# A weight stream in strict order of use: the first eight halves of the down weights are fetched behind the last half of the up weights

## The edit

One list: all eight down halves are issued behind up half 23 (q = 65), that is in the order in which they are used. The two copies of the residual rows to `res2`, which stand ahead of down half 0, move with them, and so does SP's wait for `r32_ok`. Buffers, semaphores, the arithmetic and every wait of the other engines are as they were.

```diff
 AHEAD = 8
 HALVES = 2 * G_DN + KF // 2
-AHEAD_AFTER = [2 * G_UP + j for j in (8, 8, 10, 12, 14, 17, 20, 23)]
+AHEAD_AFTER = [2 * G_DN - 1] * AHEAD
```

## The computation

```python
def conv_glu_ffn(xn, w_up, conv_ffn, w_down):     # w_up 1024 x 5632, w_down 2816 x 1024
    h = causal_dwconv(xn @ w_up, conv_ffn)        # 3 taps along the tokens
    gate, up = jnp.split(h, 2, axis=-1)
    return (jax.nn.silu(gate) * up) @ w_down

h = h + hybrid_mixer(rmsnorm(h, norm1_g[l]), ...)
h = h + conv_glu_ffn(rmsnorm(h, norm2_g[l]), w_up[l], conv_ffn[l], w_down[l])
return rmsnorm(h, norm_f)
```

## Where the time went without the edit

| | us |
|---|---|
| median of 3 runs (lowest to highest) | 412.56 (411.07 to 414.63) |
| the profiled execution: its time | 410.18 |
| its span on the slowest core, core 5 | 408.4 |
| spans of the other cores | 402.7 to 407.9 |

### Profiler output for the unedited kernel

How to read it: one execution, slowest core, us unless ns; L and a number is a source line. 1 busy time by engine, 2 the same in 40 slices (tenths; PEclk the granted TensorE clock), 3 DMA queues, 4 the chain that set the end, 5 groups by cost and what they waited for, 6 DMA issues and landing times.

```text
span 408.4 us, 5860 instructions; the slowest of 8 cores (402.7 to 408.4 us)
## 1 busy us (share of the span) xinstructions
PE 372.9 (91%) x2163; PEld 250.4 (61%) x2163; DVE 245.1 (60%) x540; ACT 162.7 (40%) x333; POOL 128.9 (32%) x118
## 2 busy tenths in 40 slices
PE   7799999688999999989999899999899998767993
PEld 3585888477888897867888778854443332222330
DVE  1678899996457554897749967364861044044343
ACT  2823634432362435765775666513330010100101
POOL 0020013135654254687996678400000000000000
PEclk9899999999999999999999999999999999898997
DMA  6993623033343132686449775698799999999500
GB/s 162 360 330 123 217 95 103 0 104 103 104 146 109 55 105 83 229 294 220 128 183 254 262 252 185 205 319 283 260 322 340 327 346 340 316 340 352 217 1 26
DMA packets 13625, 83.71 MB, mean 205 GB/s; under 512 B 1627, under 2 KB 1755, under 8 KB 4893
## 3 DMA queue, kind: packets, MB, share of 16 engines
q1 hardware_dynamic: 13517, 83.21, 61.0%
q10 hardware_dynamic: 80, 0.13, 0.1%
HBM read 82.81 MB, written 0.26 MB: 203 GB/s over the span
## 4 chain that ended last, share of the span: by engine, by line
PE 57%; DVE 18%; DMA 10%; POOL 6%; ACT 4%; issue 3%; SPq 0%; ACTq 0%; DVEq 0%; POOLq 0%
DMA ring<-wstream_in 8%; PE fb L909 6%; PE acc L536 5%; PE gb L955 5%; PE gb L909 5%; PE acc L512 4%; PE acc L513 4%; PE acc L514 4%; DVE w_l L1345 3%; DVE cy L1397 3%; PE acc L482 3%; PE acc L484 3%; PE acc L483 3%; POOL w_l L1233 3%; DMA x_in<-xT_in 3%
## 5 line engine op out<-in xcount | busy, mean ns | idle before, releaser
L970 ACT CAST w_h<-ring 128x512 fp32r<-128x512 f32 x136 | 81.8, 620 | 67.1 <-PE acc L484 33.7
L1233 POOL TENSOR_TENSOR w_l<-ring,w_h 128x512 fp32r<-128x512 f32 x51 | 72.6, 1432 | 44.4 <-ACT w_h L970 44.2
L1345 DVE TENSOR_TENSOR w_l<-ring,w_h 128x512 fp32r<-128x512 f32 x68 | 60.3, 896 | 30.5 <-ACT w_h L970 30.3
L482 PE MATMUL acc<-xg_h,w_h 128*128 128x512 f32 x112 | 46.9, 418 | 0.0
L512 PE MATMUL acc<-w_h,xw_h 128*128 128x512 f32 x96 | 42.9, 447 | 1.0 <-DVE w_l L1345 0.7
L484 PE MATMUL acc<-xg_h,w_l 128*128 128x512 f32 x112 | 43.8, 391 | 0.0
L483 PE MATMUL acc<-xg_l,w_h 128*128 128x512 f32 x112 | 43.7, 390 | 0.0
L513 PE MATMUL acc<-w_l,xw_h 128*128 128x512 f32 x96 | 38.0, 396 | 0.0
L514 PE MATMUL acc<-w_h,xw_l 128*128 128x512 f32 x96 | 37.9, 395 | 0.0
L1761 DVE TENSOR_TENSOR yc<-acc,prm 128x256 f32<-128x256 f32 x11 | 4.6, 420 | 54.0 <-PE acc L922 54.0
L909 PE MATMUL fb<-ring,r 128*32 128x512 f32 (+1 forms) x288 | 29.4, 552 | 6.4 <-DMA ring<-wstream_in 6.4
(11 more groups left out here) (314 smaller groups left out, 667.4 us busy)
## 6 DMA issues: line engine op xcount, KB each, us to landing
ring<-wstream_in SPq DMA_DIRECT2D x53, 1024.0 KB, 6.4
dn<-wstream_in SPq DMA_DIRECT2D x8, 1024.0 KB, 22.9
ring<-wstream_in SPq DMA_DIRECT2D x6, 768.0 KB, 29.6
rows_ring<-wstream_in SPq DMA_DIRECT2D x4, 1024.0 KB, 6.8
xw_ring<-wstream_in SPq DMA_DIRECT2D x3, 1024.0 KB, 10.0
x_in<-xT_in SPq DMA_DIRECT2D x4, 512.0 KB, 10.6
ring<-wstream_in SPq DMA_DIRECT2D x2, 512.0 KB, 9.6
msk<-masks_in SPq DMA_DIRECT2D x1, 832.0 KB, 8.3
```

The lines of the kernel that those rows point to most:

```text
L482: pe.matmul(o, wh, xh, start=start, stop=False)
L970: act.copy(high_of(p, hf), piece_raw(p, hf)).then_inc(sig["hi_ok"], 1)
L1233: pool.tensor_tensor(low_of(p, 1), piece_raw(p, 1), high_of(p, 1).bitcast(F32), ALU.subtract)\
L1345: dve.tensor_tensor(low_of(p, 0), piece_raw(p, 0), high_of(p, 0).bitcast(F32), ALU.subtract)\
```

## On the chip

New time over old: 0.9874, so faster.

| | before | changed |
|---|---|---|
| median, us (lowest to highest, 4 runs each) | 412.61 (411.07 to 414.63) | 407.36 (406.86 to 408.53) |
| ratio to before, 95% interval | | 0.9874 (0.9825 to 0.9923) |
| the profiled execution: time, span of the slowest core, us | 410.18, 408.4 | 408.53, 406.7 |

A forecast was written before the change was run, and what follows sets the result against it. The weight stream was taken to bound one late stretch, TensorE what follows. Of 14.6 us won in the up projection, 9.3 us return as down projection waits: 412.56 - 5.3 = 407.3 us, range 403.5 to 412.4 us.

The forecast's parts named there:

- one of its own signs of being wrong: Wrong if 307 to 346 us falls under 320 GB/s, up projection waits remain, or half 7 lands outside 380 to 385 us.
- The up projection runs through: In the up projection all 10.8 us of waits go; it ends at 365.7 us instead of 380.3 us, 14.6 us earlier.
- The stream is as long as before: Nothing is fetched less, so the stream can't end earlier; down half 7 lands at 381.2 us if it never runs dry.
- 1 us for the shallow queue: While the ring alone feeds the queue, 1 us of stream is lost, with bounds 0 and 5.3 us; half 7 at 382.2 us.
- The rate: Transfers from 307 to 346 us: 330 GB/s or more expected; under 320 GB/s the prediction is wrong.
- Waits ahead of tiles 0 and 8: In the down projection two new waits of about 4 us each, for down halves 0 to 3 and 4 to 7.
- The clock: The granted clock falls behind the new down projection waits and costs 0.8 us, with bounds 0 and 1.6 us.
- The sum: Down projection end: 400.96 - 394.9 - 0.8 = 5.3 us gained; of 14.6 us won, 9.3 us are given back as waits.
- The whole stall: Rival 1: the stream in strict order is about 5 us faster, so 10.8 us are won, 401.7 us; chance 7%.
- rivals 2 and 3: Up-half stream: rival 2 loses 5.3 us, no change at 411.6 us (24%); rival 3 loses over 6.3 us, slower (7%).
- rival 4: Queued transfers share the engines, so sorting brings up halves no sooner and the time stays at 412.6 us; chance 4%.
- the prediction's own reading of them: A longer stretch of queued work moves faster, so the changed kernel's shallow queue would be slower than the deep one.

The follow-up runs named there:

- own semaphores: The changed kernel with a semaphore for each of the eight down halves instead of one per four: 401.02 us on A, 400.93 us on C.
- first execution: The first profiled execution of the changed kernel, apart from its later runs in two more series: 408.53 us, span of the slowest core 406.7 us.
- B and C: Two series of runs on one chip, each beside the kernel before; the changed kernel unaltered took 405.15 us (ratio 0.9856) and 405.62 us (0.9887).
- waits filled: The changed kernel plus matmuls on constants into an unused bank, two ahead of tile 0 and four ahead of tile 8: 403.75 us, ratio 0.9813.
- A: A series of runs on one chip beside the kernel before, without the changed kernel unaltered; strict order with a semaphore per down half took 401.02 us.
- four moved: Against the kernel before, only down halves 4 to 7 go behind up half 23, group semaphores kept: 403.95 us, ratio 0.9816.

## Afterwards

### Why the prediction was right, and where a term was off

The time was forecast at 407.3 us and is 407.36 us; the gain at 5.3 us, measured as 5.3, 5.7 and 4.7 us in three series. Two of its terms were off on the slowest core, in opposite directions, and one of its own signs of being wrong came true.

- *The up projection runs through.* Forecast to end 365.7 - 304.5 = 61.2 us after its start; it took 61.1 us, with no wait. In the reading behind it one count is off: of the seven down halves that nobody needs yet, five stand ahead of up half 15 and land by 346 us; the other two stand ahead of up half 23.
- *The stream is as long as before, and down half 7 is fourth from its end.* Half 7 landed 76.7 us after the start on the slowest core of both profiled executions, and with own semaphores the kernel ends with the stream on every core. The last half landed 82.8 us after the start before and 83.2 us with own semaphores (mean of the cores). Forecast for half 7 was 77.7 us, with 1 us for the shallow queue. On the slowest cores that 1 us is not there, but the core read before was the latest of its eight (73.3 to 76.7 us). Against their mean (74.6 us) half 7 came 2.2 us later in the first execution and 0.3 to 0.4 us later on B and C. So the 1 us lies between what was measured, and is neither confirmed nor refuted.
- *The rate.* Forecast were 330 GB/s or more from 307 to 346 us, and under 320 GB/s the prediction was to count as wrong. It was 319 GB/s on the slowest core and 314, 318 and 323 GB/s as the mean of the cores in three executions. The estimate that only 1 us is lost in this stretch was too small: 5 to 7% over 39 us are 2 to 3 us. The time came out because most of that did not reach half 7 on B and C (above).
- *Waits ahead of tiles 0 and 8.* Forecast at some 4 us each; 2.7 and 5.0 us on the slowest core. Down halves 0 to 3 were in 63.7 us after the start, not 65.3 us.
- *The clock.* This term of the sum was mis-sized: 0.8 us, with bounds 0 and 1.6. From the start of tile 8 to the end took 399.3 - 383.65 = 15.7 us on the slowest core, not 12.7: 3.0 us. The eight cores took 12.9 to 15.7 us, where every core of the kernel before took 12.8 us. The bound came from one row of the up projection, the slice behind a wait of 3.77 us. The new wait was longer, and the low clock went on for some 6 us of work behind it (0.50 granted up to 388 us, 0.81 on average over the next 4 us), of which half is lost. Filling the waits won it back. On B and C the eight cores took 14.2 to 16.7 us. Part of that is another thing: from 388 to 390 us on, four cores of one die were granted 0.81, between the two levels, and eight matmuls took 2.28 us there. What brought that on is not shown.
- *The sum.* From the start of the up projection to the end of the down projection: 91.2 us forecast (395.7 - 304.5), 92.6 us measured on the slowest core, 96.5 us before. The gain in this stage is 3.9 us there; as the mean of the cores it is 3.0 us in the first execution and 4.4 us on B and C, less than the 5.3 us of the medians. The close hit of the median is therefore partly luck: the later start of the up projection by 2.2 us in the profiled execution shows how much the stages ahead vary between executions.
- *The rivals.* The whole stall was not won, since the stream did not get shorter. The shallow queue (rivals 2 and 3) is real in the rate, but the 5 us and more on half 7 that they need are not there: 0.3 to 2.2 us. That queued transfers share the engines (rival 4) falls: the up halves came when the order said.
- *The figures of the Trainium skill.* The Trainium skill, "DMA: Bandwidth & Descriptors" (section "Bandwidth"), gives its 341 GB/s and 425 GB/s for one transfer of 1 MB and one of 16 MB, issued from GpSimd, with the other core of the pair idle. That more queued work moves faster is the prediction's own reading of them. The runs agree with that reading in direction: 339 GB/s where three to eleven transfers of 1 MB were in flight, 314 to 323 with three or four.

What the prediction did not read from its numbers: the group of four halves behind one semaphore, not the stream, held back the rest. The prediction's own numbers showed the room: its last landing at 389.5 us, its end at 395.7 us, 6.2 us apart, where the last two tiles need about 2 us. The waits one by one won 4.7 us on C. A part of that is the clock, which the long group waits cost: with the waits filled the kernel stood at 403.75 us on A and its end 4.0 to 5.2 us behind the last landing, with own semaphores at 401.02 us and 2.1 us.

### What to carry to other kernels

Here all transfer engines were busy, and sorting the stream won nothing at its end. It moved waits to where the consumer had slack. The end of such a kernel is the last landing plus the work that hangs on it, so count that distance first. Waiting for one transfer at a time brought as much again as the reordering, and cost nothing where it was not needed. Several short waits, of up to 1.8 us each, left the granted clock at 1.00; the waits of 4 us and more lost it.

### What the runs showed of the hardware

How the clock answered to waits of different lengths was not expected in its size. In the changed kernel the eight matmuls behind waits of 4.2 to 5.0 us took 2.8 to 3.7 us instead of 1.9 on every core that had one. With four moved, waits of 2.3 to 3.1 us were followed by 2.5 to 3.6 us on four cores, and by 1.94 us on three others after waits of 2.2 to 2.6 us: the price of such a wait is not fixed. Strict order with own semaphores, whose waits are of 0.2 to 1.8 us, kept 1.00 on all cores of both executions. Its first, slowest core:

```profile
388.00:392.00 4.00, 2.46 (x12) 0.57 (x8) 0.00 (x0) 0.00 (x0) 0.00 (x0) 1.00 0.07 29
```

The second thing not expected is that a rate lower by 5 to 7% over 39 us, 2 to 3 us of transfer, moved the landing of a late half by only 0.3 to 0.4 us in two executions, and by 2.2 us in the third.
